# Expert weights in 4 MB transfers, the last second weights into freed room, and a shorter final root

### What is the reference?

```python
xn = rms_norm(x, g)
x = x + W_out(mixer(xn))
h = rms_norm(x, g_ffn)
gates = softmax(top4(h @ router_w + router_b))          # 32 experts
for e in range(32):                                     # rows of h that chose e
    gu = h_e @ w_gu[e] + b_gu[e]                        # first weights, 1024 x 2048, f32: 8 MB
    glu = min(gu[:, :1024], 7); lin = clip(gu[:, 1024:], -7, 7)
    act = glu * sigmoid(1.702 * glu) * (lin + 1)
    x += gate_e * (act @ w_down[e] + b_down[e])         # second weights, 1024 x 1024, f32: 4 MB
return x * rsqrt(mean(x * x) + 1e-6) * g_final
```

### What was edited?

From expert 4 on the first weights come in two transfers of 4 MB, with 32 KB together for each partition; experts 0 to 3 keep the four of 2 MB. TensorE waits ahead of the first and the third quarter alone. The second weights of expert 31 go into the room of the first weights of expert 30 (free by then), as one transfer of 2 MB and three of 1 MB, 0.5 MB and 0.5 MB, instead of one of 2 MB and two of 1 MB into the usual buffers. ScalarE takes the final root of `ss3 / D + eps` in one instruction, where VectorE made the argument before.

```diff
-GU_RUN = 2
+GU_RUN = 4
+LAST_ROWS = ((0, 2), (2, 3), (3, 4))
-        gu = [[at(f"gu{par}_{m}", 96 * par + 16 * m, [P, GU_RUN, 2 * D]) for m in range(4)] for par in range(2)]
+        gu = [[at(f"gu{par}_{m}", 96 * par + 32 * m, [P, GU_RUN, 2 * D]) for m in range(2)] for par in range(2)]
+        dn_last = [at(f"dn_last{h}", 16 * h, [P, DN_RUN, D]) for h in range(2)]
 ...
-            def load_gu(row, par, wait, ms=range(4)):
+            def load_gu(row, par, wait):
                 src = w_gu_rows[ds(row, D), :].rearrange("(p k) n -> p k n", p=P)
-                for m in ms:
-                    wait(m)
+                for m in range(2):
+                    wait(2 * m + 1)
                     sp.dma_start(gu[par][m][:, :, :], src[:, GU_RUN * m:GU_RUN * m + GU_RUN, :]).then_inc(
                         gu_landed[par][m], 16)
+            def load_early(e, m):
+                par = e % 2
+                src = w_gu_rows[e * D:(e + 1) * D, :].rearrange("(p k) n -> p k n", p=P)
+                sp.dma_start(gu[par][m // 2][:, m % 2 * 2:m % 2 * 2 + 2, :], src[:, 2 * m:2 * m + 2, :]).then_inc(
+                    early_landed[par][m], 16)
 ...
-            load_dn((N_E - 1) * D, lambda h: sp.wait_ge(dn_used, 2 * (N_E - 1) - 1), [0])
-            sp.wait_ge(dn_used, 2 * (N_E - 1))
-            src = w_dn_rows[(N_E - 1) * D + HALF:N_E * D, :].rearrange("(p j) n -> p j n", p=P)
-            sp.dma_start(dn[1][:, 0:2, :], src[:, 0:2, :]).then_inc(dn_early, 16)
-            sp.dma_start(dn[1][:, 2:4, :], src[:, 2:4, :]).then_inc(dn_landed[1], 16)
+            src = [w_dn_rows[(N_E - 1) * D + h * HALF:(N_E - 1) * D + (h + 1) * HALF, :].rearrange(
+                "(p j) n -> p j n", p=P) for h in range(2)]
+            sp.wait_ge(gu_used, 4 * (N_E - 2) + 1)
+            sp.dma_start(dn_last[0][:, :, :], src[0]).then_inc(last_landed[0], 16)
+            sp.wait_ge(gu_used, 4 * (N_E - 2) + 2)
+            for i, (a, b) in enumerate(LAST_ROWS):
+                sp.dma_start(dn_last[1][:, a:b, :], src[1][:, a:b, :]).then_inc(last_landed[i + 1], 16)
+            sp.wait_ge(dn_used, 2 * N_E)
 ...
                 for m in range(4):
-                    pe.wait_ge(gu_landed[par][m], 8 * E + 16)
+                    if early:
+                        pe.wait_ge(early_landed[par][m], 16 * early)
+                    elif m % 2 == 0:
+                        pe.wait_ge(gu_landed[par][m // 2], 8 * E - 16)
 ...
-                pe.wait_ge(dn_landed[0], 16 * (e + 1))
-                down(0, 4, actT_last).then_inc(dn_used, 1)
-                pe.wait_ge(dn_early, 16)
-                down(1, 4, actT_last, range(0, 2))
-                pe.wait_ge(dn_landed[1], 16 * (e + 1))
-                down(1, 4, actT_last, range(2, 4)).then_inc(dn_used, 1)
+                pe.wait_ge(last_landed[0], 16)
+                down(0, 4, actT_last, dn=dn_last).then_inc(dn_used, 1)
+                for i, (a, b) in enumerate(LAST_ROWS):
+                    pe.wait_ge(last_landed[i + 1], 16)
+                    last = down(1, 4, actT_last, range(a, b), dn_last)
+                last.then_inc(dn_used, 1)
 ...
-                act.wait_ge(var3_ready, t + 1)
-                A(rstd3[:, t:t + 1], rstd3[:, t:t + 1], ACT.Sqrt).then_inc(sd3_ready, 1)
+                act.wait_ge(ss3_ready, t + 1)
+                A(rstd3[:, t:t + 1], ss3[:, t:t + 1], ACT.Sqrt, scale=1.0 / D, bias=eps).then_inc(sd3_ready, 1)
 ...
-            rsqrt_mean(ss3, rstd3, 0, ss3_ready, var3_ready)
             reciprocal_of(rstd3, 0, sd3_ready)
 ...
-            rsqrt_mean(ss3, rstd3, 1, ss3_ready, var3_ready)
             reciprocal_of(rstd3, 1, sd3_ready)
```

More of the change, by code:

```diff
@@ L163, in program @@
         spare = stat[:, 27:28]
+        eps = stat[:, 28:29]
         cneg, cpos = stat[:, 32:40], stat[:, 40:48]
@@ L190, in program @@
         hi_ready, lo_ready, filled, evicted = sem("hi_ready"), sem("lo_ready"), sem("filled"), sem("evicted")
-        gu_landed = [[sem(f"gu_landed{p}_{m}") for m in range(4)] for p in range(2)]
+        gu_landed = [[sem(f"gu_landed{p}_{m}") for m in range(2)] for p in range(2)]
+        early_landed = [[sem(f"early_landed{p}_{m}") for m in range(4)] for p in range(2)]
         dn_landed = [sem(f"dn_landed{h}") for h in range(2)]
@@ L230, in program @@
         actT_filled, actT_ready, y_ready = sem("actT_filled"), sem("actT_ready"), sem("y_ready")
-        dn_early, added, held = sem("dn_early"), sem("added"), sem("held")
-        moe_done, ss3_ready, var3_ready, sd3_ready, fin_ready = (sem(n) for n in (
-            "moe_done", "ss3_ready", "var3_ready", "sd3_ready", "fin_ready"))
+        added, held = sem("added"), sem("held")
+        last_landed = [sem(f"last_landed{i}") for i in range(4)]
+        moe_done, ss3_ready, sd3_ready, fin_ready = (sem(n) for n in (
+            "moe_done", "ss3_ready", "sd3_ready", "fin_ready"))
         w_gu_rows = w_gu.rearrange("l e k n -> (l e k) n")
@@ L314, in _ @@
                 if u == 15:
-                    load_gu(D, 1, lambda m: sp.wait_ge(s_filled, H), [0])
+                    sp.wait_ge(s_filled, H)
+                    load_early(1, 0)
                 if u == 16:
-                    load_gu(D, 1, lambda m: sp.wait_ge(filled, 28), [1])
+                    sp.wait_ge(filled, 28)
+                    load_early(1, 1)
             load_dn(0, lambda h: sp.wait_ge(filled, 36), [0])
[L319 to L324, removed]
+            sp.wait_ge(filled, 36)
+            load_early(1, 2)
+            sp.wait_ge(mix_ready, 4)
+            load_early(1, 3)
+            for m in range(2):
+                sp.wait_ge(lo_ready, 76 + 4 * m)
+                load_early(0, m)
+            sp.wait_ge(filled, 40)
+            load_early(0, 2)
+            load_early(0, 3)
+            for m in range(4):
+                sp.wait_ge(gu_used, m + 1)
+                load_early(2, m)
+            load_dn(D, lambda h: sp.wait_ge(dn_used, h + 1))
+            for m in range(4):
+                sp.wait_ge(gu_used, 4 + m + 1)
+                load_early(3, m)
+            load_dn(2 * D, lambda h: sp.wait_ge(dn_used, 2 + h + 1))
+            with sp.Fori(2, N_E // 2, 1) as i:
                 load_gu(i * (2 * D), 0, lambda m: sp.wait_ge(gu_used, 4 * (2 * i) + (m + 1 - 8)))
@@ L633, in combine, with up @@
                 return last
-            def up(E, X, par, first=False):
+            def up(E, X, par, first=False, early=0):
                 if first:
@@ L646, in up @@
                 for m in range(4):
-                    pe.wait_ge(gu_landed[par][m], 8 * E + 16)
+                    if early:
+                        pe.wait_ge(early_landed[par][m], 16 * early)
+                    elif m % 2 == 0:
+                        pe.wait_ge(gu_landed[par][m // 2], 8 * E - 16)
                     if first and m == 2:
                         pe.wait_ge(xg_ready, 1)
-                    for r in range(GU_RUN):
-                        k = GU_RUN * m + r
+                    for r in range(2):
+                        k = 2 * m + r
                         for c in range(2):
@@ L654, in up @@
                                 last = mm(ps[64 * h:64 * h + 64, 4 + c, :], xg[:, k * SLOTS:(k + 1) * SLOTS],
-                                          gu[par][m][:, r, c * D + h * HALF:c * D + (h + 1) * HALF],
+                                          gu[par][m // 2][:, m % 2 * 2 + r, c * D + h * HALF:c * D + (h + 1) * HALF],
                                           start=False, stop=k == KT - 1)
@@ L670, in turn_act, with down @@
                 last.then_inc(actT_filled, 1)
-            def down(half, bank=6, src=actT, js=range(DN_RUN)):
+            def down(half, bank=6, src=actT, js=range(DN_RUN), dn=dn):
                 for j in js:
@@ L678, in down, with expert @@
                 return last
-            def expert(E, X, par, meanwhile=None, first=False, at_once=False):
-                up(E, X, par, first)
+            def expert(E, X, par, meanwhile=None, first=False, at_once=False, early=0):
+                up(E, X, par, first, early)
                 turn_weights(X, par)
@@ L704, in expert @@
                 for half in range(2):
-                    pe.wait_ge(dn_landed[half], 16 * E + 16 * (par + 1))
+                    pe.wait_ge(dn_landed[half], 16 * E + 16 * (par + 1) - 16 * at_once)
                     down(half).then_inc(dn_used, 1)
@@ L756, in last_step @@
                     combine(1, t, y_last, stop=True).then_inc(moe_done, 1)
-            expert(0, 0, 0, lambda: (open_y(0), open_y(1)), first=True)
-            expert(0, 0, 1, add_b_down)
+            expert(0, 0, 0, lambda: (open_y(0), open_y(1)), first=True, early=1)
+            expert(0, 0, 1, add_b_down, early=1)
             most = most_rows(pe)
-            with pe.Fori(1, STEPS // 2, 1) as i:
+            for par in range(2):
+                expert(2, 2, par, early=2)
+            with pe.Fori(2, STEPS // 2, 1) as i:
                 for par in range(2):
```

(1 more changed line is left out.)

### Where does the old version spend its time?

One profiled execution on the slowest core, in us unless ns is written; L12 is line 12 of the kernel. 1 busy time (PEld: TensorE's weight loads), 2 busy tenths in 40 slices (PEclk: granted clock), 3 DMA queues, 4 the chain that ended last, 5 costly groups with the idle time before them and its releaser, 6 DMA issues.

```text
span 1231.3 us, 17454 instructions
## 1 busy us (share of the span) xinstructions
PE 1127.3 (92%) x7358; PEld 585.6 (48%) x7358; DVE 341.0 (28%) x590; ACT 219.6 (18%) x361; POOL 222.3 (18%) x99
## 2 busy tenths in 40 slices
PE   8969879999999999988988898988989999998886
PEld 8859779999433333333333333333333333333332
DVE  5982686332511112111111111111111211111111
ACT  5436735634200000000000000000000000000001
POOL 6938966685000000000000000000000000000000
PEclk9989989999999999999999999999999999999999
DMA  9434426659899999999999999999999999999995
GB/s 259 168 137 145 145 87 254 232 210 420 367 423 427 426 431 428 427 430 428 427 429 430 427 428 430 427 429 429 428 428 429 427 425 428 427 428 431 425 428 216
DMA packets 54533, 450.13 MB, mean 366 GB/s; under 512 B 7168, under 2 KB 9280, under 8 KB 29632
## 3 DMA queue, kind: packets, MB, share of 16 engines
q1 hardware_dynamic: 54208, 448.80, 88.2%
q0 software_dynamic: 144, 0.52, 0.1%
q10 hardware_dynamic: 144, 0.26, 0.1%
HBM read 448.00 MB, written 1.05 MB: 365 GB/s over the span
## 4 chain that ended last, share of the span: by engine, by line
DMA 45%; PE 38%; issue 7%; POOL 5%; DVE 3%; ACT 1%; SPq 0%; POOLq 0%; DVEq 0%
DMA dn<-in_w_down 45%; PE ps L675 13%; PE ps L654 11%; POOL w_lo L379 5%; PE ps L432 2%; PE ps L429 2%; PE ps L428 2%; PE ps L631 1%; PE ps L598 1%; ACT w_hi L811 1%; PE ps L452 1%; PE ps L447 1%; PE ps L448 1%; PE ps L644 0%; PE ps L669 0%
## 5 line engine op out<-in xcount | busy, mean ns | idle before, releaser
L654 PE MATMUL ps<-gu,xg 128*64 128x512 f32 x2048 | 446.6, 592 | 8.8 <-DMA gu<-in_w_gu 8.8
L654 PEld LDWEIGHTS ps<-gu,xg 128*64 128x64 f32 x2048 | 145.3, 137 | 292.3 <-issue 269.0
L675 PE MATMUL ps<-dn,actT 128*64 128x512 f32 x992 | 234.9, 623 | 50.1 <-DMA dn<-in_w_down 49.9
L379 POOL TENSOR_TENSOR w_lo<-land,w_hi 128x1024 fp32r<-128x1024 f32 x80 | 217.1, 2741 | 75.2 <-ACT w_hi L811 75.1
L1296 DVE TENSOR_SCALAR g<-ps 128x512 f32<-128x512 f32 x32 | 22.1, 692 | 665.6 <-PE ps L654 665.6
L675 PEld LDWEIGHTS ps<-dn,actT 128*64 128x64 f32 x992 | 70.1, 142 | 205.8 <-issue 125.6
L428 PE MATMUL ps<-x_hi,w_hi 128*128 128x256 f32 x384 | 97.2, 290 | 8.4 <-ACT w_hi L811 5.8
L429 PE MATMUL ps<-x_lo,w_hi 128*128 128x256 f32 x384 | 96.1, 287 | 0.0
L811 ACT ACTIVATE w_hi<-land 128x1024 fp32r<-128x1024 f32 x80 | 80.1, 1052 | 52.3 <-PE ps L432 39.4
L428 PEld LDWEIGHTS ps<-x_hi,w_hi 128*128 128x128 f32 x384 | 75.2, 196 | 8.8 <-issue 8.8
L429 PEld LDWEIGHTS ps<-x_lo,w_hi 128*128 128x128 f32 x384 | 75.3, 196 | 0.1
(11 more groups left out here) (257 smaller groups left out, 927.0 us busy)
## 6 DMA issues: line engine op xcount, KB each, us to landing
gu<-in_w_gu SPq DMA_DIRECT2D x128, 2048.0 KB, 27.7
dn<-in_w_down SPq DMA_DIRECT2D x63, 2048.0 KB, 25.2
land<-in_w_in SPq DMA_DIRECT2D x13, 2048.0 KB, 7.9
land<-in_w_proj_rnn SPq DMA_DIRECT2D x2, 2048.0 KB, 8.9
land<-in_w_proj_attn SPq DMA_DIRECT2D x2, 2048.0 KB, 8.0
land<-in_w_out SPq DMA_DIRECT2D x2, 2048.0 KB, 7.6
land<-in_w_in SPq DMA_DIRECT2D x2, 1024.0 KB, 8.7
dn<-in_w_down SPq DMA_DIRECT2D x2, 1024.0 KB, 7.7
```

Of the source, the lines that this page charges most:

```text
L379: pool.tensor_tensor(w_lo[:, q % PIECES], land[q // PIECES][:, :, (q % PIECES) * P:(q % PIECES + 1) * P], w_hi[:, q % PIECES].bitcast(f32) ...
L654: last = mm(ps[64 * h:64 * h + 64, 4 + c, :], xg[:, k * SLOTS:(k + 1) * SLOTS], gu[par][m][:, r, c * D + h * HALF:c * D + (h + 1) * HALF], ...
L675: last = mm(ps[64 * h:64 * h + 64, bank, :], src[:, j, half * SLOTS:(half + 1) * SLOTS], dn[half][:, j, h * HALF:(h + 1) * HALF], start=ha ...
```

### What were the times without the change?

| what | value |
|---|---|
| median of 3 runs | 1234.54 us (1233.27 to 1234.69) |
| profiled execution, its own time | 1233.06 us |
| its span | 1231.3 us |
| PE busy | 1127.3 us (92%) |
| DMA, whole span | 450.13 MB, mean 366 GB/s |
| L654, `up` matmuls | 446.6 us busy, 8.8 us idle before, for DMA |
| L675, `down` matmuls | 234.9 us busy, 50.1 us idle before, 49.9 for DMA |
| chain that ended last | DMA 45%, PE 38%, issue 7%, POOL 5% |

### What was predicted before the run?

The prediction took the transfers as the bound while the experts run. Rate 3.3 us, root 0.5 us and tail -0.2 us summed to 3.6 us saved, giving 1230.9 us, range 1227.8 to 1234.3 us.

### Did it help?

Change in run time: -0.41%.

| | before | changed |
|---|---|---|
| median of 6 runs each | 1234.72 us | 1229.74 us (1228.3 to 1230.92) |
| ratio of the times, 95% interval | | 0.9959 (0.9948 to 0.9970) |
| profiled execution, its span | 1231.3 us | 1227.6 us |

The change made the kernel 5.0 us faster, by 0.41%. The two profiled executions differ by 3.7 us; the one of before (1233.06 us) took less than any of its six timed runs.

A forecast was written before the change was run, and what follows sets the result against it.

The forecast's parts named there:

- The bound: While the experts run, transfers set the time: 428 GB/s from 500 to 1100 us; time is bytes over rate plus what follows.
- The rate: First weights of 28 experts: 32 KB packets spare each engine 16 an expert, 4 to 11 ns each; 3.3 us taken.
- two end marks less per expert: Halved transfers of the first weights: fewer end marks add a little to the packets' 1.8 to 4.9 us.
- The tail: After expert 31's last first weights: transfers end 3.3 us sooner, TensorE starts later, ends at 1221.3 against 1221.1 us; -0.2 us.
- the new room gives nothing: Expert 31's second weights: transfers no longer wait for `down`, but TensorE's later start, 24.9 us before its end, leaves no gain.
- The root: Final root at the kernel's end: VectorE's step is lost twice, 0.14 us each and the hand-overs; 0.5 us gained.
- The rival: Rate does not rise; `up` 3.65 us later delays TensorE every expert, tail keeps 2 us: 1236.5 us; no separate chance given.

### Why the forecast of 1230.9 us held, and which of its terms were off

**The bound.** The step was that the transfers set the time while the experts run. It holds. In the changed kernel an expert still ends with TensorE waiting for DMA, and the period went with the packets: 29.215 us with runs of 32 KB, 29.365 us with 16 KB (before), 29.669 us with 8 KB in a kernel that was otherwise the changed one. The forecast read 29.65 us from the last two experts before, which is not the steady period; its sum does not use it.

**The rate, the largest term.** The step was that each packet has a fixed time of 4 to 11 ns, that 16 packets an engine and expert are spared, and that this gives 3.3 us. The mechanism was right and the size was small. The main cause of the measured gain is this: the weights arrive sooner because runs of 32 KB need half the packets of runs of 16 KB. The fixed time is 9.4 ns, from 0.150 us an expert over 16 packets. Over the 28 experts with long runs that would be 4.2 us, an estimate; the traces come near it. The last first weights are in use at 1192.70, 1192.96 and 1193.57 us in three kernels with runs of 32 KB, and at 1196.40, 1197.05 and 1197.46 us in three with 16 KB: 3.9 us between the means.

The forecast read the fixed time out of the first 30 us before, taken as mostly 2 KB packets. They are not: of 7500 packets there 5712 are under 2 KB. From 12 to 14 us all but one are of 2 KB, and there the rate is 384 GB/s, 85 ns a packet; with the 612 ns of a 16 KB packet that gives 10 ns. So the lower end of its estimate, 4 ns, came from a peak of 412 GB/s in a single slice, and the upper end, 11 ns, from the steadier slices was nearer.

When half as many transfers kept packets of 16 KB, the kernel took 1234.14 us, as before (ratio 0.9999, 0.9989 to 1.0009), and the period was that of before. So the "two end marks less per expert" that were to add a little add nothing. The runs show a time for each separate run of bytes; whether it passes in the DMA engine or in the memory's reads they do not tell apart.

The Trainium skill, "DMA: Bandwidth & Descriptors", section "Anatomy of one DMA — SWDGE (gpsimd) path", calls the bubble of the semaphore write tiny, about one cycle; the runs, in which SyncE issues the transfers and not GpSimd, agree. The same page, section "Why small descriptors are slow (HBM only)", names a fixed overhead of about 3 cycles for each packet; at the 850 MHz that it gives for the fabric that is an estimate of 3.5 ns, and the runs show 9.4 ns, so the measurement decides.

**The tail.** The step was that TensorE, which now waits for the whole second half of expert 31's first weights, needs 24.9 us from there and ends as late as before, so that the new room gives nothing. The two effects are real and the balance was off: -0.2 us forecast, +1.0 measured. The trace has 23.80 us from there to the copy of `y_last`, against 24.78 before. The term was mis-sized in good part because it took 7.3 us for each of three times 32 multiplications (twice 3.65), where the trace shows 7.04 to 7.09; that is some 0.7 us. With the loads in quarters and the new room kept, this stretch is 22.33 us and the kernel takes 1231.76 us. So the room is worth 2.45 us by itself in this stretch and the coarse arrival costs 1.47. With the room undone and the coarse loads kept, the stretch is 27.98 us: the last loads then wait for the `down`, which the coarser `up` has put off, and the rate falls to 267 GB/s from 1190 to 1206 us. Of its 4.2 us over the changed kernel some 1.7 are a lower clock of TensorE behind the wait.

**The two parts of the change need each other.** With the short root in all three, the coarse loads without the new room bring the time to 0.9988 of before (1.5 us less), the new room without the coarse loads to 0.9976 (3.0 us less), and both to 0.9959 (5.0 us less by the medians). So "the new room gives nothing" was near the balance of the two effects at the end, and wrong of the room itself: without it most of what the rate gives is lost again.

**The root.** The step was 0.5 us for VectorE's instruction and hand-overs, taken away twice. The last output transfer is indeed issued 0.53 us earlier. The end of the kernel does not follow: with the root in two steps again, 9.64 us lie between `y_last` and the end, and with the short root 9.62 to 10.23 us in five traces. The first and largest output transfer, 512 KB, leaves only 0.10 us earlier, and the last one, 256 KB, follows it on the same queue. From issue to landing the last one takes 2.7 to 3.3 us with the short root, and 2.1 and 2.7 us in the two traces with two steps. That queueing takes the gain is argued; that the gain is missing is what the traces show.

**The rival** was that the rate does not rise with the run and the later `up` makes TensorE late at every expert. Neither holds: the period fell, and TensorE still waits 1.94 us for the second weights where it waited 2.08 to 2.10, so it catches up within each expert.

**The sum.** Forecast 3.3 + 0.5 - 0.2 = 3.6 us; by the runs 4.2 (the estimate) + 1.0 + 0 = 5.2, and 5.0 us measured. That the total came as near as 1230.9 to 1229.74 us is in part luck: the root was put 0.5 us too high, the rate 0.9 and the tail 1.2 us too low. The two profiled executions alone show 3.7 us: 2.83 up to the last first weights, 0.98 from there to `y_last`, less 0.11 behind it. Between the wait at 495 us and the last first weights they show 701.19 - 697.89 = 3.3 us over some 24 experts, for which 0.150 us each gives 3.6. The changed kernel came to that first wait 0.47 us later than before (495.68 against 495.21 us), so this pair shows no gain of the first experts with long runs. TensorE is busy 39.97 of 40 us from 410 us on in both, which could hide one; that is argued. With runs of 8 KB that wait came at 498.19 us, so there a loss did show.

### What carries over to other kernels?

Where a queue of large transfers is the bound, count packets and not transfers: run length decides what is left, and two points of run length give a fixed time for a packet that forecasts a third to 0.01 us. A coarser transfer cost nothing in the steady state here and was paid once, at the end, by what the reader could have done with the first part; look for a place where the last loads need not wait for that later reader, and measure both parts apart and together. An instruction taken out behind the last result counts only if the last transfer's landing moves, not its issue.

### What did the runs show of the hardware that was not expected?

- A transfer to 64 neighbouring partitions runs at about half the rate. With each 4 MB load cut into partitions 0 to 63 and 64 to 127, more than half of the slices from 500 to 1100 us show 204 to 216 GB/s, where the same bytes to 128 partitions came at 430, and the kernel took 2015 us. The Trainium skill, "SBUF — State Buffer", section "Door 1: The DMA port swizzle", says that bit 6 of the partition number picks one of two ports of a cluster, so that 64 neighbouring partitions reach 8 of 16 ports. By that rule half the rate is what is to be expected, and the trace agrees.
- TensorE's granted clock fell after some of its longer waits. In the changed kernel it waited 2.63 us ahead of the `up` at 1164.34 us, and 32 multiplications took 8.79 us; after 1.78 us of waiting at 1193.57 us they took 7.09. The windows show a granted clock of 0.80 and 1.00, where 1.00 is 2.4 GHz and 0.80 a mean between that and the lower level of 1.2 GHz (from 1166 to 1168 us it was 0.50):

```profile
1164.40:1172.90 8.50, 8.50 (x32) 2.54 (x32) 0.00 (x0) 0.00 (x0) 0.00 (x0) 0.80 1.03 436
...
1193.60:1200.60 7.00, 7.00 (x34) 2.43 (x36) 0.00 (x0) 0.00 (x0) 0.00 (x0) 1.00 1.00 426
```

  In the kernel with half the transfers and short runs the last `up` followed a wait of 2.73 us and took 8.49 us for 32 multiplications, and `y_last` came 25.21 us after it instead of 23.80. With the last second weights put back, a wait of 2.42 us was followed by 8.78 us for 32, just ahead of `y_last`. So the lower clock cost 1.4 and 1.7 us where TensorE has no slack. The length of the last wait does not decide it alone: in the changed kernel waits of 1.94 us were followed by the lower clock at 495.68 us (0.80) and by the full one at 554.12 us (1.00).
- 32 KB of one partition, four rows of 8 KB that lie together, go as one packet: 10444 large packets carried 258 MB, where pieces of 16 KB would need over 15700.
